# Rotating x's heads in block two on whole tiles: four operations in a scratch, cosines and sines laid out in full

**Profiler page.** How to read it: one execution, slowest core, us unless ns; L and a number is a source line. 1 busy time by engine, 2 the same in 40 slices (tenths; PEclk the granted TensorE clock), 3 DMA queues, 4 the chain that set the end, 5 groups by cost and what they waited for, 6 DMA issues and landing times.

```text
span 2589.0 us, 45188 instructions
## 1 busy us (share of the span) xinstructions
PE 2487.2 (96%) x19099; PEld 1617.8 (62%) x19099; DVE 1160.4 (45%) x2748; ACT 446.6 (17%) x1000; POOL 112.6 (4%) x143
## 2 busy tenths in 40 slices
PE   7899999999999999999999997999999999999998
PEld 6659984765444343443433335997459958876993
DVE  5746675664210110102102216567656665354676
ACT  2231000223111010111112221000331001032000
POOL 1000000000100000000000010110100000040001
PEclk9999999999999999999999999999999999999999
DMA  7656544877999999999999994865315553232542
GB/s 226 214 196 212 169 174 162 267 249 260 334 423 423 410 415 418 405 421 406 409 419 419 423 416 152 169 213 174 119 59 170 165 177 98 98 98 88 174 165 96
DMA packets 245051, 652.67 MB, mean 252 GB/s; under 512 B 19897, under 2 KB 159553, under 8 KB 214000
## 3 DMA queue, kind: packets, MB, share of 16 engines
q1 hardware_dynamic: 236832, 625.37, 64.3%
q0 software_dynamic: 7344, 22.97, 3.6%
q10 hardware_dynamic: 672, 1.41, 0.1%
HBM read 636.92 MB, written 12.78 MB: 251 GB/s over the span
## 4 chain that ended last, share of the span: by engine, by line
PE 83%; DMA 9%; DVE 6%; issue 1%; ACT 1%; SPq 1%; DVEq 0%; POOL 0%; ACTq 0%; POOLq 0%
PE pacc L1443 15%; PE pacc L1525 9%; PE pt L1123 8%; PE pt L1443 6%; PE pacc L1481 6%; PE pacc L1552 5%; PE pt L1525 5%; PE pt L1481 3%; DMA ring<-in_moe_w_gate 3%; PE po L1525 3%; PE pada L1568 2%; PE pacc L1380 2%; PE pt L1420 2%; PE pt L2099 2%; PE pacc L1190 2%; DMA biasb<-in_moe_w_down 2%
## 5 line engine op out<-in xcount | busy, mean ns | idle before, releaser
L1525 PE MATMUL pacc<-ring,bigc 128*32 128x384 f32 (+1 forms) x1624 | 164.3, 541 | 7.7 <-DMA ring<-in_moe_w_gate 4.7
L1443 PE MATMUL pacc<-probT,prob 128*128 128x128 f32 x1440 | 170.9, 275 | 0.7 <-issue 0.7
L1443 PEld LDWEIGHTS pacc<-probT,prob 128*128 128x128 f32 x1440 | 165.7, 192 | 0.9 <-issue 0.9
L1552 PE MATMUL pacc<-ring,bigc 128*32 128x512 f32 x1376 | 163.6, 593 | 1.6 <-DMA ring<-in_moe_w_down 1.2
L1123 PE MATMUL pt<-ring,hT 128*128 128x256 f32 x704 | 158.4, 384 | 1.9 <-DVEq L2538 1.4
L3164 DVE TENSOR_TENSOR gateb<-kT,pt 128x512 f32<-128x512 f32 (+1 forms) x20 | 12.4, 621 | 328.2 <-PE pt L1525 327.8
L1123 PEld LDWEIGHTS pt<-ring,hT 128*128 128x128 f32 x704 | 134.3, 193 | 24.3 <-issue 5.5
L1481 PE MATMUL pacc<-prob,chunks 128*128 128x512 f32 x282 | 135.7, 592 | 0.0
L2816 DVE TENSOR_TENSOR prob<-ring 128x512 f32<-128x512 f32 x86 | 59.5, 692 | 158.9 <-PE pacc L1443 106.0
L1525 PEld LDWEIGHTS pacc<-ring,bigc 128*32 128x32 f32 x1624 | 56.3, 110 | 104.5 <-issue 81.3
L1552 PEld LDWEIGHTS pacc<-ring,bigc 128*32 128x32 f32 x1376 | 49.7, 110 | 97.1 <-issue 87.1
(11 more groups left out here) (549 smaller groups left out, 4187.3 us busy)
## 6 DMA issues: line engine op xcount, KB each, us to landing
ring<-in_moe_w_down SPq DMA_DIRECT2D x86, 1024.0 KB, 12.6
ring<-in_w_gate_up SPq DMA_DIRECT2D x66, 1024.0 KB, 5.1
ring<-in_w_ada SPq DMA_DIRECT2D x48, 1024.0 KB, 5.5
ring<-in_moe_w_up SPq DMA_DIRECT2D x34, 1024.0 KB, 17.0
ring<-in_moe_w_up SPq DMA_DIRECT2D x45, 768.0 KB, 10.9
ring<-in_w_down SPq DMA_DIRECT2D x33, 1024.0 KB, 4.8
ring<-in_moe_w_gate SPq DMA_DIRECT2D x32, 1024.0 KB, 17.4
ring<-in_moe_w_gate SPq DMA_DIRECT2D x35, 768.0 KB, 16.1
```

Of the source, the lines that this page charges most:

```text
L1443: ins = pe.matmul(bank_[:, o:o + P], left(k), right(k), start=(k == 0), stop=(k == 3))
L1525: ins = pe.matmul(into[32 * j:32 * j + 32, 0:w].rearrange("p (t n) -> p t n", n=2 * 32), rows_of[:, kc, 32 * g:32 * g + 32], strip_columns ...
L1552: ins = pe.matmul(down_main[32 * j:32 * j + 32, :], made[:, 2 * t + k, 32 * g:32 * g + 32], w[:, k, 512 * h:512 * h + 512], start=(t == k ...
```

**Old kernel.**

| | us |
|---|---|
| median of 3 runs | 2595.93 |
| lowest and highest | 2590.73 and 2596.52 |
| the profiled execution's own time | 2590.9 |
| its span in the profile | 2589.0 |
| PE busy | 2487.2 (96%) |
| DVE busy | 1160.4 (45%) |
| ACT busy | 446.6 (17%) |

**Task.**

```
qkv = a_lat @ w_qkv
q = rope_2d_axial(rms_norm_2(qkv[..., :nq].reshape(B, L, Hq, dh), g_q), L)
k = rope_2d_axial(rms_norm_2(qkv[..., nq:nq + nk].reshape(B, L, Hk, dh), g_k), L)
...
def rope_2d_axial(x, length):
    t = jnp.arange(length)
    d = x.shape[-1] // 2
    return jnp.concatenate([rope_1d(x[..., :d], t // GRID_W), rope_1d(x[..., d:], t % GRID_W)], -1)
```

**Change tried.** x's five rotated tiles no longer go to their place in `big` until they are finished. The gain's product lands densely in `head_even` (512 columns of `kT` that nothing else uses then), the scaling works there in place, and the rotation is four operations for both token tiles at once: the second halves by the sines with a minus sign, the first halves by the sines (both 128x256), the whole tile by the cosines (128x512), and their sum (128x512), which goes to `big`. For this the cosines are stored for all 64 numbers of a head (`cos2`: 128 columns instead of 64) and the sines for all four heads of a tile (`sin2`: 256 instead of 64). The constants grow from 2270 to 2526 columns, all of it in the DMA on SP's queue: from 2134 to 2390 columns, 4 x 256 x 128 bytes = 131 KB more.

```diff
-                    ("na", S), ("cos2", QT * 32), ("sin2", QT * 32), ("freq", 8), ("iota", P), ("before", P),
+                    ("na", S), ("cos2", QT * 64), ("sin2", QT * 4 * 32), ("freq", 8), ("iota", P), ("before", P),
...
-    put("cos2", np.cos(ang))
-    put("sin2", np.sin(ang))
+    put("cos2", np.repeat(np.cos(ang)[:, :, :, None, :], 2, 3))
+    put("sin2", np.repeat(np.sin(ang)[:, :, None, :, :], 4, 2))
...
+        head_even = kT[:, 3072:3584]
...
-                go(ve.tensor_tensor(heads, pt[b][:, :].rearrange("p (t h d) -> p t h d", t=QT, d=HD),
+                even, odd, crossed = head_even, ropet[:, 512:1024], ropet[:, 0:512]
+                normal = heads if i else even.rearrange("p (t h d) -> p t h d", t=QT, d=HD)
+                go(ve.tensor_tensor(normal, pt[b][:, :].rearrange("p (t h d) -> p t h d", t=QT, d=HD),
...
-                    link(ve.tensor_tensor(heads, heads, free(r[:, 0:1], [[4, QT], [1, 4], [0, HD]]), ALU.mult))
-                    if i == 0 and item[0] == "x":
-                        for q in range(QT):
-                            x1, x2 = [free(buf[:, q * w + o * HD + 16 * e:q * w + o * HD + 16 * e + 1],
-                                           [[HD * step, 4], [32, 2], [1, 16]]) for e in range(2)]
-                            cos, sin = [free(cst(name)[:, 32 * q:32 * q + 1], [[0, 4], [16, 2], [1, 16]])
-                                        for name in ("cos2", "sin2")]
-                            rotate(x1, x2, cos, sin, (4, 2, 16))
+                    link(ve.tensor_tensor(normal, normal, free(r[:, 0:1], [[4, QT], [1, 4], [0, HD]]), ALU.mult))
+                    if i == 0:
+                        x1, x2 = [free(even[:, e:e + 1], [[32, 16], [1, 16]]) for e in (0, 16)]
+                        b1, b2 = [free(crossed[:, e:e + 1], [[32, 16], [1, 16]]) for e in (0, 16)]
+                        sin = free(cst("sin2")[:, 0:1], [[16, 16], [1, 16]])
+                        go(ve.scalar_tensor_tensor(out=b1, in0=x2, scalar=-1.0, in1=sin, op0=ALU.mult, op1=ALU.mult))
+                        go(ve.tensor_tensor(b2, x1, sin, ALU.mult))
+                        go(ve.tensor_tensor(odd.rearrange("p (t h d) -> p t h d", t=QT, d=HD), normal,
+                                            free(cst("cos2")[:, 0:1], [[64, QT], [0, 4], [1, HD]]), ALU.mult))
+                        settle()
+                        link(ve.tensor_tensor(heads, odd.rearrange("p (t h d) -> p t h d", t=QT, d=HD),
+                                              crossed.rearrange("p (t h d) -> p t h d", t=QT, d=HD), ALU.add))
```

**Forecast.** PE was taken to bound the kernel (83% of the chain), a faster DVE helping only where PE waits. Two stalls at -0.8 each and one clock fall at -1.7 gave -3.3 us: 2595.9 to 2592.6 us, range 2586 to 2596.5.

**Outcome.** The kernel needs nearly the same time, 0.16% more.

| | before | after |
|---|---|---|
| median, us | 2592.1 (22 runs) | 2597.19 (22 runs) |
| lowest and highest, us | 2588.11 and 2599.57 | 2592.05 and 2600.3 |
| the profiled execution's own time, us | 2590.9 | 2597.26 |
| DVE busy, us | 1160.4 | 1158.3 |

The changed kernel takes 1.0016 times the time of the one before (95% interval 1.001 to 1.0022), about 4 us more (5.1 by the two medians). That is within the 0.3% of the prediction, but on the other side of zero from its -3.3 us, and the median lies 0.7 us above its range. The table also shows that the forecast stood on a high footing: 22 runs of the kernel before have their median at 2592.1, not at the 2595.9 of the three shown. From there the forecast would have been 2588.8, and the miss is 8.4 us.

The account below looks back on a forecast made before the run.

Parts of the forecast that it names:

- What bounds the kernel, and which rotations count: PE bounds the chain; of five DVE rotations only x4's and x1's end PE stalls, before kx and q0: -1.6 us.
- The rotation's size: On DVE, each tile's rotation falls from 2.88 to 2.09 us, saving about 0.8 in each of five tiles.
- The bound of 2.61: Dear case of the new DVE rotation: both half-tile operations at 0.60, nothing overlapped, 2.61 us, saving only 0.27.
- rival (c): Operations on runs of 16 are as dear as L3476: -0.5 us on the path, no clock fall goes, 2595.4 us; chance 0.06.
- The stalls: PE's waits before kx and q0 shrink from 2.71 to 1.9 and from 3.38 to 2.6 us.
- The clock: PE's half-speed fall behind the kx stall goes, -1.7 us; the one behind the q0 stall stays, 0.
- (a): Both half-speed falls, behind the stalls before kx and q0, go: -5.0 us, 2590.9 us; chance 0.24.
- (b): Neither half-speed fall, behind the stalls before kx and q0, goes: -1.6 us, 2594.3 us; chance 0.13.
- The constants: 131 KB more on SP's queue near the start, 0.40 us at 330 GB/s, 0.49 us covered: delay costs 0 to 0.9, taken as 0.
- The transfer behind the heads: POOL's 3556 KB table move after x3 starts some 4 us earlier, PE's feed-forward beside it 3.3 earlier: counted as nothing.
- Rival (e): Earlier table move causes a second 2.85 us "issue" stall of PE with a clock fall: +1.2 us, 2597.2 us; chance 0.08.
- The footing: Base of the forecast: median of the runs shown, 2595.9 us, 5.0 above the profiled execution's 2590.9.

Follow-up runs that it names:

- run 1: Changed kernel, with POOL's table move waiting for the sixth turn of heads on PE instead of the last rotation: 2591.0 us, ratio 0.9991 to the kernel before.
- run 6: Changed kernel with x3 alone rotated in the old way again: 2589.66 us against 2592.74 for the kernel before, ratio 0.9988.
- run 7: Changed kernel with POOL's table move taken out of the context's feed-forward into the attention, some loads reordered: 2605.48 us, ratio 1.0043 to the kernel before.
- run 3: Kernel before, old rotations, with POOL's table move released early, between the two halves of x3's rotation: 2598.07 us against 2592.1, ratio 1.0022.
- run 4: Kernel before with 256 more columns of constants that nothing reads: 2593.24 us against 2592.1, ratio 1.0004.
- run 5: Kernel before with only x3 rotated the new way, constants wide: 2596.99 us against 2592.1, ratio 1.002.
- run 8: Kernel before with POOL's table move taken out of the feed-forward into the attention, some loads reordered: 2606.98 us, ratio 1.0053.

**Why the prediction was wrong.**

- **What bounds the kernel, and which rotations count**: right. x4's and x1's end a stall, x3's does not. The sum of -3.3 us came in the heads' stretch of after and of runs 1 and 6, with 3.2, 3.35 and 3.2; run 7 gained 1.5 there.
- **The rotation's size**: right. Four rows of x4 in after, DVE:

```profile
1595.37 0.43 DVE L3799 SCALAR_TENSOR_TENSOR chunks<-kT,const 128x256 f32<-128x256 f32 x1
1595.71 0.42 DVE L3800 TENSOR_TENSOR chunks<-kT,const 128x256 f32<-128x256 f32 x1
1596.05 0.69 DVE L3801 TENSOR_TENSOR chunks<-kT,const 128x512 f32<-128x512 f32 x1
1596.77 0.69 DVE L3804 TENSOR_TENSOR big<-chunks 128x512 f32<-128x512 f32 x1
```

  From 1595.37 to 1597.46 they take 2.09 us, the sum that was worked out. The runs of 16 numbers cost nothing: 0.42 and 0.43 for 256, as in the earlier trace rows. The bound of 2.61, and rival (c) with it, fall.
- **The stalls**: right, 1.91 and 2.58 for 1.9 and 2.6.
- **The clock**: as forecast at both places of this execution, though not by a reason that holds. The granted clock of after behind kx and behind q0 (length, PE busy, clock, DMA):

```profile
1598.50:1599.50 1.00, 1.00 (x6) 1.00 0.29 59
...
1618.00:1619.00 1.00, 1.00 (x4) 0.50 0.91 284
```

  Full speed behind the stall of 1.91 us, half behind the one of 2.58, so here neither (a) nor (b) came. But run 7 stood as long before kx and fell all the same: the clock was 0.50 from 1596 to 1598, and the projection of x1 took what it takes in the kernel before.

```profile
1594.10 0.44 PE L1095 MATMUL po<-const,big 128*128 128x128 f32 x2 [1.90 <-DVEq L3805]
...
1594.59 8.76 PE L1123 MATMUL pt<-ring,hT 128*128 128x256 f32 x32
```

  So 1.9 us was not on a safe side. The -1.7, half of the sum, came in three of the four profiled executions with such a stall; that after was one of them is in part luck, and (b) stays open as a rival for other executions.
- **The constants**: the value of 0 can't be told from the truth. The DMA took 0.36 us longer on the mean, near the 0.40 reckoned from the queue's rate; but the cover of 0.49 us is a thing of one execution, since PE's wait differed from 0.20 to 1.64 us with the old constants alone.
- **"The transfer behind the heads"**: this is the step that failed. It says that the move and PE's feed-forward "keep their place to each other within 0.8 us. I count nothing". The shifts came as forecast: counted from the projection of x4, the move starts 3.99 us earlier and the tile 3.19, so the move went from 0.01 us behind the tile to 0.79 ahead of it. What was wrong is that this was held for small, and so the 3.3 us that the feed-forward of after takes longer (220.52 against 217.23) stood in the sum as nothing. The rows of POOL and SP that stood side by side in the trace of before, 1632.97 and 1632.96, were not compared; against a lead of 0.01 us a shift of 0.8 decides. The price could be seen there too: the tile ahead of the move takes 5.3 us, and the three that SP issued behind it, from 1646.48 to 1655.52 of before, landed only after 27.6 to 29.7, without a wait of PE.

```profile
ring<-in_w_gate_up SPq DMA_DIRECT2D x3, 1024.0 KB, 27.8
```

- **Rival (e)** named the right transfer, the right stretch and the right time (2597.2), by a mechanism that did not come: no second "issue" stall appeared; the one at 1669.59 kept its 2.85 us. What PE lacked more than before was data, and not instructions. The time fits by luck: it was added up on the high footing, and from 2592.1 it would have been 2593.4. It had a chance of 0.08 because "both sides move by nearly the same".
- **The footing**: the median of three runs lay 3.8 us above that of 22. Without that the forecast would have missed by more.

What stays open: in the profiled executions the 3.2 us gained in the heads' stretch and the 3.3 lost in the feed-forward come to about nothing, so most of the 4 to 5 us of the medians has no place yet. That the loss comes with the order is shown all the same: the three kernels with the move ahead have medians of 2596.99 to 2598.07, those with the tile ahead and the move in the feed-forward 2589.66 to 2593.24. Of the 6.4 us between the two profiled executions 1.56 lie ahead of the gathered rows, 0.84 in the wait for them, whose length differs among all kernels here (7.41 in run 1, 8.72 in run 6), and 0.94 between them and the projection of x4. Some 3 us more arise after the feed-forward (+3.44 at 1853.32, +5.24 at 1864.81, +6.4 at the end), where after runs longer at half speed (behind 1853.32 a mean clock of 0.74 over 11.5 us, against 1.00 in the same place before). The stall before L1191, at 1853.32 in after, is 2.94 us, as long as before's at 1849.88, yet PE ran behind it at half speed. The granted clock there in after:

```profile
1853.00:1854.00 1.00, 0.68 (x2) 0.50 1.09 347
```

And behind the same stall of 2.93 us in run 6, where it was full:

```profile
1850.00:1851.00 1.00, 1.00 (x8) 1.00 1.13 358
```

In run 3 it was half from the start, in runs 1 and 4 from the second or third us on, in run 5 full. So it goes neither with the rotations (runs 3 and 4 have the old ones) nor with the tile (late in run 5, early in run 1); what decides it was not tried.

**What to carry to other kernels.**

When an edit lets an engine signal earlier, list the DMAs which that signal releases and set their issue times beside those of the other queues: a shift is small only against the lead that it eats up, and a lead of 0.01 us is undone by any larger one. If a long transfer has no early reader, tie its start to the thing that must go first (here the turn of the last heads), not to whatever happened to come at the right moment. And look for the hidden operations, not only for those on the path: the rotation that was "hidden with 0.4 us to spare" was the one that did the harm.

**What the runs showed of the hardware.**

A move of many packets on POOL's queue does not share evenly with a weight tile that comes behind it. The packets in 1636 to 1640 and in 1640 to 1660 of after, by queue (count, MB, share of the 16 engines' time); q0 carries the move and q1 the tile:

```profile
q0 software_dynamic: 60, 0.43, 102.5%
q1 hardware_dynamic: 2, 0.00, 0.1%
...
q0 software_dynamic: 280, 1.99, 95.4%
q1 hardware_dynamic: 253, 0.26, 3.6%
```

The move's packets are of 7.1 KB (1.99 MB by 280) and the tile's of 1.0 (0.26 MB by 253). In the second stretch they come nearly one for one, so the tile gets about an eighth of the bytes, and it lands 2.1 us behind the move (1633.11 + 40.2 = 1673.3, against 1632.32 + 38.9 = 1671.2); PE goes on at 1673.40. The Trainium skill, in "DMA: Bandwidth & Descriptors", section "Queues, rings and completion order", says that each DMA engine takes turns between the queues that have work, a whole packet at a time. By that, as an estimate, a queue of seven times smaller packets is left with a seventh of the other's bytes, and in the second stretch the trace agrees (253 to 280). In the first it does not: there the tile got 2 packets beside 60. Nor does it in the kernel before: from 1640 to 1660 the move had 284 packets and the tiles 2, though three tiles were issued from 1646.48 to 1655.52.

When the tile was ahead, by only 0.01 us, none of that happened: it landed in 5.3 us, and the move was no slower for it (38.3). The lead at which the order turns lies between those 0.01 us and the -0.79 of the changed kernel; nearer it was not measured.

Beside the same move PE stands without a wait that the profile shows: "issue" stalls of 2.85 us in the feed-forward, and of 4.09, 7.78 and 3.47 us in the attention of runs 7 and 8, though little else used the DMA engines there. With the move 4.5 us later in the feed-forward (run 1) the stall was 0.32. That PE's instructions come late beside the move is the reading that fits this. In each of the stalls of 2.85 us (before and after) and of runs 7 and 8 the trace has one packet of 16 KB on a queue that it calls "instruction": in before it starts at 1667.95, in the stall from 1667.55 to 1670.40, in after at 1667.12, in the one from 1666.74 to 1669.59. Whose instructions these are, and that the stall ends by them, is not shown. An idle DMA is thus no proof that a long transfer costs nothing beside it.
